# Second attention of a two-block kernel: one PE order for two items, output products ahead of the turns, turns four items behind, four buffers of weights

## The chip, the cores and the metric

One Trainium2 chip, of which the kernel uses one core. The metric is the device time of one execution in microseconds (us), here the median of 3 runs. Lower is better.

## The reference, cut to what matters

Two transformer blocks run one after the other on 512 tokens of width 1024. The change lies in the mixer of the second block. Its head outputs are made by softmax attention of several kinds:

```
proj = xn @ w_in                                 # queries, keys, values, gate logits
o_cmp = softmax(q @ kc.T + bias) @ vc            # 8 heads, 31 compressed blocks of keys
o_slc = selected_attention(q, ks, vs, ...)       # 8 heads; with 512 tokens every block is selected
o_win = banded_attention(q, kw, vw, window=512)  # 8 heads, causal
o_a = g[0] * o_cmp + g[1] * o_slc + g[2] * o_win
o_b = banded_attention(q_b, k_b, v_b, window=128, sinks)   # 8 other heads
out = concat(o_a, o_b) @ w_out
```

For one head and one block of 128 queries each branch is softmax(logits + bias) times a gate, times the values.

## The kernel before, in words

All matrix products of the weights are done in three products of rounded parts (hi times hi, lo times hi, hi times lo). A weight unit is loaded by SP (L1771, L1779), rounded by ACT (w_hi, L633), its rest is made by POOL (w_lo, L659), and TensorE (PE) uses it. The ring has six slots.

The second attention (`at2`) is a list of 96 items (`items2`). One item is one head, one branch, one block `i` of 128 queries. Groups 0 to 3 have 16 items each: for each `i` two branches (selected, window) of two heads, over (i+1)*128 keys. Groups 4 to 7 are the sliding window of 128 tokens: 8 items each, two heads for each `i`, over 128 keys (i = 0) or 256. Items n and n+1 (n even) are the two heads of one pair: same keys, same size.

The work on one item goes through these steps:

- **logits** (PE, L993) for both items of the pair, into three banks in turn; two matmul records for each matmul in fp32;
- **reduce** (DVE, L1148): adds the bias, writes the map into one of two buffers `L0`, and the row extreme;
- **exp** (ACT, L1093, for the sliding window also the sink, L1092) into the weights `W[:, n % 2]`, which are the tile `sq`;
- **scale** (DVE, L1170 and L1176, for the sliding window L1169, L1170, L1174): by one over the sum and the gate;
- **turn** (PE, L1045): transposes of the weights, 128 keys each;
- **copy** of the turned weights (ACT, L1101) into one of four slots of `O`;
- **heads** (PE, L1015): values times turned weights for the pair, in one PSUM bank; several branches of one `i` add up there;
- **moving the output out**: for groups 0 to 3 by DVE (`dve_heads_out`, L1258), for groups 4 to 7 by ACT (`act_heads_hi`, L1267) and then DVE (`dve_heads_lo`, L1274).

`pe_attn`, `act_attn` and `dve_attn` write out one loop over the item number for each engine; an engine runs its steps strictly in that order. In `pe_attn` one step of item n is: logits of n and n+1 (n even), half of the filling, turn of item n-2, the other half of the filling, heads of the pair n-5, n-4 (n odd). So on PE two items are: logits, 2 fills, turn, 4 fills, turn, 2 fills, heads. **Filling** is work that does not depend on the attention: the remaining projections (24 matmuls of 512 columns each, L1297), the first layer of the compression (L1348, L1350, L1352) and the first three output units of the mixer (L1286). The table `FILL2` says how many fill matmuls an item gets. Heads wait until the output of the pair before them has been moved out (`soft_heads`, the wait on `o_done`), also where the columns differ.

Everything else is hung on the loops as **hooks** with an item number (`hook(at2, engine, step, what)`): `act0` and `dve0` run at the start of a step, `act`, `dve` and `pe` at its end. Among them are ACT's rounding of the next weight unit (`act_next`), the windows of the compression (`pool_windows`, `act_windows`: ACT waits in its queue for POOL's windows), the gelu of the compression (`act_gelu`), the compressed softmax on DVE (`dve_cmp_*`), its products on PE (`pe_cmp_pv`, L1701, hooks at items 70, 72, 74, 76), their sums on DVE (`dve_cmp_add`, L1710, items 71, 73, 75, 77), and the split of the finished heads (`act_sum_hi`, items 78 to 81; `dve_sum_lo`, items 79 to 82).

`act_attn` at step n does exp of n-1, copy of n-2, then its hooks. `dve_attn` at step n does reduce of n, scale of n-1, then its hooks. After the loop PE goes on with the rest of the output product (`pe_wo_rest`) and the last feed-forward layer.

Of the kernel before, what the change touches and what calls it, by code (L numbers as in the profile page):

```python
# [39 lines left out]
P = 128  # L40
# [118 lines left out]

FILL2 = [4] * 48 + [6] * 4 + [0] + [6] * 4 + [0] + [3] * 8 + [0] + [3] * 8 + [0] + [3] * 8  # L160
FILL2 = FILL2 + [0, 0] + [4, 3] * 5 + [1] + [6, 6, 6]

# [45 lines left out]
def build(nc, weights, x_t, params, rows, table_t, bias_line, out_t):  # L208
    with ExitStack() as top:
# [70 lines left out]

        W, WT = sq, tmp
        line = O[0:N_DIFF, 0, 0:LINE]
        kpair = V[:, 1, 0:2, :]
# [10 lines left out]
        def LM(m, n):  # L294
            return (L0, L1)[m][:, n % 2, :]
# [539 lines left out]

        HEADS_PS = 5

        def item(items, **what):
# [131 lines left out]
        def item_bank(it):  # L970

            return ITEM_PS + it.n % (2 if it.kind == "soft" else 3)

        def pe_attn(pe, a, fill=None, per_item=()):
# [44 lines left out]

            for n in range(len(items) + (4 if a is at2 else 3)):  # L1020
                f = per_item[n] if n < len(per_item) else 0
                early, late = f if isinstance(f, tuple) else (f - f // 2, f // 2)
                for what in a.hooks["pe0"].get(n, []):
                    what(pe)
                it = items[n] if n < len(items) else None
                if it is not None and n in a.groups:
                    wait_evac(pe, a, it.group)
                if it is not None and (it.kind == "diff" or n % 2 == 0) and not ahead(n):
                    logits(n)
                run_fill(early)  # L1030
                if ahead(n + 1):
                    logits(n + 1)
                if 2 <= n < len(items) + 2:
                    it = items[n - 2]
                    if it.kind == "sb":
                        pe.wait_ge(a.s_read, it.map0 + 1)
                    else:
                        pe.wait_ge(a.comb, it.exps)
                    if it.kind == "soft":
                        if it.n >= 2:  # L1040
                            pe.wait_ge(a.wt_ready, it.n - 1)
                    elif it.n >= 3:
                        pe.wait_ge(a.o_done, it.n - 2)
                    for kb in range(it.nk // P):
                        mm = pe.transpose(PS[:, item_bank(it), bass.ts(kb, P)], W[:, it.n % 2, bass.ts(kb, P)], ident[:, :])  # L1045
                    mm.then_inc(a.turned, 1)
                run_fill(late)
                if a is at2:
                    if n >= 5 and n % 2 == 1:
                        soft_heads(n - 5)  # L1050
                elif n >= 3:
                    it = items[n - 3]
                    pe.wait_ge(a.wt_ready, it.n + 1)
                    for kb in range(it.nk // P):
                        mm = pe.matmul(PS[:, item_bank(it), 0:it.dv], WT[:, it.n % 2, bass.ts(kb, P)], it.v[kb],
                                       start=(kb == 0), stop=(kb == it.nk // P - 1))
                    mm.then_inc(a.pv_done, 1)
                for what in a.hooks["pe"].get(n, []):
                    what(pe)

        def act_attn(act, a, link, after):
            items = a.items
            for n in range(len(items) + (6 if a is at2 else 2)):
                for what in a.hooks["act0"].get(n, []):
# [14 lines left out]
                if 1 <= n < len(items) + 1 and items[n - 1].kind != "sb":  # L1079
                    it = items[n - 1]  # L1080
                    if it.kind != "diff" and it.n >= 2:
                        act.wait_ge(a.turned, it.n - 1)
                    act.wait_ge(a.s_read, it.map0 + len(it.maps))
# [6 lines left out]
                    else:  # L1090
                        if it.sink is not None:
                            act.activation(it.st[:, 5:6], it.sink, ACT.Exp, bias=it.st[:, 2:3], scale=-1.0)  # L1092
                        act.activation(W[:, it.n % 2, 0:it.nk], LM(0, it.n)[:, 0:it.nk], ACT.Exp,  # L1093
                                       bias=it.st[:, 2:3], scale=-1.0, accum_out=it.st[:, 4:5]).then_inc(a.exp_done, 1)
                if 2 <= n < len(items) + 2:
                    it = items[n - 2]
                    act.wait_ge(a.turned, it.n + 1)
# [13 lines left out]
        def dve_attn(dve, a, link, after):  # L1111
            items = a.items
            for n in range(len(items) + (6 if a is at2 else 4)):
                if n >= 4 and a is at1:
# [37 lines left out]
                if 1 <= n < len(items) + 1 and items[n - 1].kind != "sb":  # L1152
# [14 lines left out]
                    else:  # L1167
# [3 lines left out]
                        after(c)  # L1171
                        w = W[:, it.n % 2, 0:it.nk]
                        if it.gate is None:
# [577 lines left out]
        for p in range(8):  # L1751
            for i in range(TB):
                last = groups2[p] + (4 * i + 2 if p < 4 else 2 * i)
                if p < 4:
                    hook(at2, "dve", last + 6, dve_heads_out(p, i, last // 2))
                else:
                    hook(at2, "act0", last + 6, act_heads_hi(p, i, last // 2))
                    hook(at2, "dve", last + 6, dve_heads_lo(p, i))

# [505 lines left out]
```

## Time and profile before

| | |
|---|---|
| median of 3 runs | 1652.2 us (1651.65 to 1653.19) |
| profiled execution | 1651.5 us, of which 1649.7 us from the first to the last instruction |
| PE busy | 1615.0 us, 98% of the span |
| DVE, ACT, POOL busy | 44%, 41%, 46% of the span |
| second attention | from 1037.5 to 1244.3 us of the span |

The time of the profiled execution stands beside its span: 1.8 us lie outside the first and the last instruction. Matmuls are pipelined, so the duration of a matmul in the trace overlaps with that of the next; the cost of a run of matmuls is read from the start of its first to the start of the next run. "Idle before" is the time in which an engine had nothing to run, with what ended it.

### The profile page before, as it was taken

The numbers are of one execution on the slowest core, as the hardware profiler recorded it, in microseconds if no ns is written. First come the engines' busy times: TensorE is split into PE (matmuls) and PEld (weight loads), VectorE is DVE, ScalarE is ACT, GpSimd is POOL, SyncE is SP. The second block draws the span as 40 slices with busy tenths as digits, with TensorE's granted clock in tenths as the row PEclk, the third lists the DMA queues.
The fourth block names the chain that finished last, engine by engine and source line by source line (L and its number), as shares of the span: only waits on it lengthen the run. The fifth ranks groups of instructions, "written<-read, shape, count | busy, mean of one in ns | idle before, by whom it ended". The sixth has DMA issues, their size and how long they took to land.

```text
span 1649.7 us, 20890 instructions
## 1 busy us (share of the span) xinstructions
PE 1615.0 (98%) x8116; PEld 1316.0 (80%) x8116; DVE 718.4 (44%) x1368; ACT 675.7 (41%) x1195; POOL 761.3 (46%) x581
## 2 busy tenths in 40 slices
PE   9999999999999999999999999989999999999997
PEld 8787888888888888888888888766667888888886
DVE  7176747874443227222212225556773312112224
ACT  6356645543344235322223234556573422223322
POOL 7424454574445552744444553443114544444550
PEclk9999999999999999999999999999999999999999
DMA  5411102332323222332323222222002323223231
GB/s 204 147 52 52 52 1 102 128 100 93 102 90 102 95 97 76 103 103 90 102 91 101 98 94 98 82 76 67 27 27 90 102 90 102 92 100 99 94 103 51
DMA packets 49666, 147.35 MB, mean 89 GB/s; under 512 B 5152, under 2 KB 13728, under 8 KB 49568
## 3 DMA queue, kind: packets, MB, share of 16 engines
q1 hardware_dynamic: 48232, 143.39, 26.3%
q10 hardware_dynamic: 1336, 2.63, 0.5%
q8 instruction: 65, 1.06, 0.3%
q14 instruction: 33, 0.27, 0.1%
HBM read 142.84 MB, written 3.41 MB: 89 GB/s over the span
## 4 chain that ended last, share of the span: by engine, by line
PE 79%; DVE 3%; POOL 2%; ACT 2%; issue 1%; DMA 1%; SPq 0%; DVEq 0%; ACTq 0%; POOLq 0%
PE PS L597 20%; PE PS L598 20%; PE PS L599 20%; PE PS L1286 4%; PE PS L558 4%; PE PS L1297 2%; PE PS L566 2%; PE PS L993 2%; POOL w_lo L659 1%; PE PS L1015 1%; PE PS L1045 1%; DVE sq L1176 1%; DMA stage<-in_weights 1%; DVE L L1148 1%; PE PS L619 0%
## 5 line engine op out<-in xcount | busy, mean ns | idle before, releaser
L659 POOL TENSOR_TENSOR w_lo<-stage,w_hi 128x512 fp32r<-128x512 f32 x522 | 709.2, 1383 | 825.0 <-ACT w_hi L633 824.1
L633 ACT ACTIVATE w_hi<-stage 128x1024 fp32r<-128x1024 f32 x262 | 274.8, 1056 | 526.8 <-DMA stage<-in_weights 523.4
L597 PE MATMUL PS<-H_hi,w_hi 128*128 128x512 f32 x992 | 386.1, 389 | 0.4 <-DVE rcol L1495 0.4
L598 PE MATMUL PS<-H_lo,w_hi 128*128 128x512 f32 x992 | 386.0, 389 | 0.0
L599 PE MATMUL PS<-H_hi,w_lo 128*128 128x512 f32 x992 | 385.9, 389 | 0.0
L597 PEld LDWEIGHTS PS<-H_hi,w_hi 128*128 128x128 f32 x992 | 186.2, 188 | 39.4 <-DVE rcol L1495 0.7
L599 PEld LDWEIGHTS PS<-H_hi,w_lo 128*128 128x128 f32 x992 | 186.2, 188 | 38.8
L598 PEld LDWEIGHTS PS<-H_lo,w_hi 128*128 128x128 f32 x992 | 186.2, 188 | 38.5
L597 PE MATMUL PS<-A_hi,w_hi 128*128 128x512 f32 x528 | 205.6, 389 | 0.5 <-DVE A_lo L770 0.5
L598 PE MATMUL PS<-A_lo,w_hi 128*128 128x512 f32 x528 | 205.4, 389 | 0.0
L599 PE MATMUL PS<-A_hi,w_lo 128*128 128x512 f32 x528 | 205.4, 389 | 0.0
L785 DVE TENSOR_TENSOR conv<-PS,rstd 128x512 f32<-128x512 f32 x88 | 56.5, 685 | 341.2 <-PE PS L599 331.9
L770 DVE TENSOR_TENSOR A_lo<-A,A_hi 128x512 fp32r<-128x512 f32 x66 | 84.0, 1279 | 227.3 <-ACT A_hi L714 227.3
L597 PEld LDWEIGHTS PS<-A_hi,w_hi 128*128 128x128 f32 x528 | 99.1, 188 | 21.9 <-DVE A_lo L770 1.3
L599 PEld LDWEIGHTS PS<-A_hi,w_lo 128*128 128x128 f32 x528 | 99.1, 188 | 20.6
L598 PEld LDWEIGHTS PS<-A_lo,w_hi 128*128 128x128 f32 x528 | 99.1, 188 | 20.4
L795 DVE SCALAR_TENSOR_TENSOR conv<-tmp,par,conv 128x511 f32<-128x511 f32 (+1 forms) x88 | 78.2, 943 | 3.9 <-ACT conv L737 3.3
L1045 PE MATMUL PS<-ident,sq 128*128 128x128 f32 x336 | 62.5, 279 | 16.1 <-DVE sq L1176 11.8
L1297 PE MATMUL PS<-H_hi,w_hi 128*128 128x512 f32 x168 | 74.0, 440 | 0.3 <-DVE QB L956 0.3
L1045 PEld LDWEIGHTS PS<-ident,sq 128*128 128x128 f32 x336 | 42.2, 141 | 37.5 <-DVE sq L1176 19.3
L1297 PE MATMUL PS<-H_hi,w_lo 128*128 128x512 f32 x168 | 71.3, 424 | 0.0
L1297 PE MATMUL PS<-H_lo,w_hi 128*128 128x512 f32 x168 | 69.5, 413 | 0.0
(240 smaller groups left out, 2074.0 us busy)
## 6 DMA issues: line engine op xcount, KB each, us to landing
stage<-in_weights SPq DMA_DIRECT2D x254, 512.0 KB, 3.3
stage<-in_weights SPq DMA_DIRECT2D x32, 128.0 KB, 2.9
out_t<-Y SPq DMA_DIRECT2D x8, 256.0 KB, 2.0
X<-in_x_t SPq DMA_DIRECT2D x3, 512.0 KB, 7.7
bias_line<-bias_line ACTq DMA_DIRECT2D x1, 1270.0 KB
strip<-bias_line ACTq DMA_DIRECT2D x1, 1024.0 KB, 5.1
stage<-in_weights SPq DMA_DIRECT2D x2, 256.0 KB, 4.4
V<-QF SPq DMA_DIRECT2D x4, 128.0 KB, 2.7
```

The costliest lines, as they stand in the source:

```text
L558: pe.matmul(PS[:, j, :], w[:, (u0 + j) % RING, bass.ts(c, P)], H_hi[:, c, :], start=(k == 0 and w is w_hi), stop=False)
L597: pe.matmul(out, a, h_hi, start=first, stop=False, skip_group_check=skip)
L598: pe.matmul(out, a, h_lo, start=False, stop=False, skip_group_check=skip)
L599: return pe.matmul(out, b, h_hi, start=False, stop=last, skip_group_check=skip)
L633: act.activation(w_hi[:, slot, :], stage[:, slot, :], ACT.Copy).then_inc(hi_done, 1)
L659: lo = pool.tensor_tensor(w_lo[:, slot, cols], stage[:, slot, cols], w_hi[:, slot, cols].bitcast(F32), ALU.subtract)
L770: dve.tensor_tensor(A_lo[:, f % DEEP, :], A[:, f, :], A_hi[:, f % DEEP, :].bitcast(F32), ALU.subtract).then_inc(a_lo_done, 1)
L785: dve.tensor_tensor(z[j], PS[:, pair_bank(n) + j, :], rstd[:, :], ALU.mult).then_inc(zs, 1)
L795: dve.scalar_tensor_tensor(out=y, in0=z[j][:, 0:T - back], scalar=c, in1=y, op0=ALU.mult, op1=ALU.add).then_inc(conv_step, 1)
L1045: mm = pe.transpose(PS[:, item_bank(it), bass.ts(kb, P)], W[:, it.n % 2, bass.ts(kb, P)], ident[:, :])
L1286: mm = pe.matmul(PS[:, j, :], w[:, u % RING, cols], h, start=(g == 0 and x == 0), stop=(g == 7 and x == 2))
L1297: mm = pe.matmul(PS[:, bank, :], w[:, u % RING, bass.ts(k, P)], h[:, k, :], start=(k == 0 and x == 0), stop=(k == KC - 1 and x == 2))
```

## The change

PE's loop for the second attention goes by blocks of two items, n and n+1. In a block come: logits of n and n+1, heads of the pair n-6, turns of n-4 and n-3, then all fills of the block in one run, then the PE hooks of both items. The weights get four buffers (the two halves of `sq` and the two of `tmp`) in the place of two. ACT's copy of the turned weights follows four items behind (`LAG`) in the place of two, and its exp waits for the turn of the item four before. ACT moves the heads of the sliding window out at the end of step last+6 (before: at its start), DVE at step last+7 (before: last+6). `FILL2` is written anew with the same 366 fills: 8 for a block of two, then 12, 6, 0, 6, 0, 0, 7, 6.

```diff
--- before.py
+++ after.py
@@ -157,8 +157,9 @@
 TURN_ORDER = [[c if kind == "diff" else 4 + c for kind, c in GROUPS1], list(range(8))]
 
 
-FILL2 = [4] * 48 + [6] * 4 + [0] + [6] * 4 + [0] + [3] * 8 + [0] + [3] * 8 + [0] + [3] * 8
-FILL2 = FILL2 + [0, 0] + [4, 3] * 5 + [1] + [6, 6, 6]
+FILL2 = [8] * 24 + [12] * 4 + [6] * 8 + [0] + [6] * 4 + [0, 0]
+FILL2 = FILL2 + [7] * 6 + [6, 6]
+FILL2 = [f for block in FILL2 for f in (0, block)]
 
 
 def fill2_steps(name):
@@ -279,6 +280,9 @@
             hid = sb("hid", [P, 2, 2, 2 * NCMP], ctx=scope)
 
         W, WT = sq, tmp
+
+        def soft_weights(it):
+            return (sq, tmp)[it.n % 4 // 2][:, it.n % 2, 0:it.nk]
         line = O[0:N_DIFF, 0, 0:LINE]
         kpair = V[:, 1, 0:2, :]
 
@@ -834,6 +838,7 @@
             return [slice(a, min(a + width, nk)) for a in range(0, nk, width)]
 
         HEADS_PS = 5
+        LAG = {"at1": 2, "at2": 4}
 
         def item(items, **what):
             items.append(Item(**what))
@@ -1017,7 +1022,41 @@
                                        stop=(kb == blocks - 1 and (x.add or x.gate is None)))
                 mm.then_inc(a.pv_done, 1)
 
-            for n in range(len(items) + (4 if a is at2 else 3)):
+            def turn(it):
+
+                if it.kind == "sb":
+                    pe.wait_ge(a.s_read, it.map0 + 1)
+                else:
+                    pe.wait_ge(a.comb, it.exps)
+                if it.kind == "soft":
+                    if it.n >= 2:
+                        pe.wait_ge(a.wt_ready, it.n - 1)
+                elif it.n >= 3:
+                    pe.wait_ge(a.o_done, it.n - 2)
+                w = soft_weights(it) if it.kind == "soft" else W[:, it.n % 2, 0:it.nk]
+                for kb in range(it.nk // P):
+                    mm = pe.transpose(PS[:, item_bank(it), bass.ts(kb, P)], w[:, bass.ts(kb, P)], ident[:, :])
+                mm.then_inc(a.turned, 1)
+
+            if a is at2:
+                for n in range(0, len(items) + 6, 2):
+                    both = (n, n + 1)
+                    for what in [w for x in both for w in a.hooks["pe0"].get(x, [])]:
+                        what(pe)
+                    if n < len(items):
+                        if n in a.groups:
+                            wait_evac(pe, a, items[n].group)
+                        logits(n)
+                    if n >= 6:
+                        soft_heads(n - 6)
+                    if 4 <= n < len(items) + 4:
+                        turn(items[n - 4])
+                        turn(items[n - 3])
+                    run_fill(sum(per_item[x] for x in both))
+                    for what in [w for x in both for w in a.hooks["pe"].get(x, [])]:
+                        what(pe)
+                return
+            for n in range(len(items) + 3):
                 f = per_item[n] if n < len(per_item) else 0
                 early, late = f if isinstance(f, tuple) else (f - f // 2, f // 2)
                 for what in a.hooks["pe0"].get(n, []):
@@ -1031,24 +1070,9 @@
                 if ahead(n + 1):
                     logits(n + 1)
                 if 2 <= n < len(items) + 2:
-                    it = items[n - 2]
-                    if it.kind == "sb":
-                        pe.wait_ge(a.s_read, it.map0 + 1)
-                    else:
-                        pe.wait_ge(a.comb, it.exps)
-                    if it.kind == "soft":
-                        if it.n >= 2:
-                            pe.wait_ge(a.wt_ready, it.n - 1)
-                    elif it.n >= 3:
-                        pe.wait_ge(a.o_done, it.n - 2)
-                    for kb in range(it.nk // P):
-                        mm = pe.transpose(PS[:, item_bank(it), bass.ts(kb, P)], W[:, it.n % 2, bass.ts(kb, P)], ident[:, :])
-                    mm.then_inc(a.turned, 1)
+                    turn(items[n - 2])
                 run_fill(late)
-                if a is at2:
-                    if n >= 5 and n % 2 == 1:
-                        soft_heads(n - 5)
-                elif n >= 3:
+                if n >= 3:
                     it = items[n - 3]
                     pe.wait_ge(a.wt_ready, it.n + 1)
                     for kb in range(it.nk // P):
@@ -1060,7 +1084,8 @@
 
         def act_attn(act, a, link, after):
             items = a.items
-            for n in range(len(items) + (6 if a is at2 else 2)):
+            lag = LAG[a.name]
+            for n in range(len(items) + (8 if a is at2 else 2)):
                 for what in a.hooks["act0"].get(n, []):
                     what(act)
                 if n < len(items) and items[n].kind == "sb":
@@ -1078,8 +1103,8 @@
                     act.activation(z, z, ACT.Ln, bias=1.0).then_inc(a.pre_done, 1)
                 if 1 <= n < len(items) + 1 and items[n - 1].kind != "sb":
                     it = items[n - 1]
-                    if it.kind != "diff" and it.n >= 2:
-                        act.wait_ge(a.turned, it.n - 1)
+                    if it.kind == "soft" and it.n >= 4:
+                        act.wait_ge(a.turned, it.n - 3)
                     act.wait_ge(a.s_read, it.map0 + len(it.maps))
                     if it.kind == "diff":
                         for m in range(2):
@@ -1090,10 +1115,10 @@
                     else:
                         if it.sink is not None:
                             act.activation(it.st[:, 5:6], it.sink, ACT.Exp, bias=it.st[:, 2:3], scale=-1.0)
-                        act.activation(W[:, it.n % 2, 0:it.nk], LM(0, it.n)[:, 0:it.nk], ACT.Exp,
+                        act.activation(soft_weights(it), LM(0, it.n)[:, 0:it.nk], ACT.Exp,
                                        bias=it.st[:, 2:3], scale=-1.0, accum_out=it.st[:, 4:5]).then_inc(a.exp_done, 1)
-                if 2 <= n < len(items) + 2:
-                    it = items[n - 2]
+                if lag <= n < len(items) + lag:
+                    it = items[n - lag]
                     act.wait_ge(a.turned, it.n + 1)
                     if it.kind == "soft":
                         if it.n >= 4:
@@ -1110,7 +1135,7 @@
 
         def dve_attn(dve, a, link, after):
             items = a.items
-            for n in range(len(items) + (6 if a is at2 else 4)):
+            for n in range(len(items) + (8 if a is at2 else 4)):
                 if n >= 4 and a is at1:
                     it = items[n - 4]
                     dve.wait_ge(a.pv_done, it.n + 1)
@@ -1169,7 +1194,7 @@
                             after(link(dve.tensor_scalar(it.st[:, 4:5], it.st[:, 4:5], it.st[:, 5:6], None, ALU.add)))
                         c = link(dve.reciprocal(it.st[:, 6:7], it.st[:, 4:5]))
                         after(c)
-                        w = W[:, it.n % 2, 0:it.nk]
+                        w = soft_weights(it)
                         if it.gate is None:
                             dve.tensor_scalar(w, w, it.st[:, 6:7], None, ALU.mult).then_inc(a.comb, 1)
                         else:
@@ -1754,8 +1779,8 @@
                 if p < 4:
                     hook(at2, "dve", last + 6, dve_heads_out(p, i, last // 2))
                 else:
-                    hook(at2, "act0", last + 6, act_heads_hi(p, i, last // 2))
-                    hook(at2, "dve", last + 6, dve_heads_lo(p, i))
+                    hook(at2, "act", last + 6, act_heads_hi(p, i, last // 2))
+                    hook(at2, "dve", last + 7, dve_heads_lo(p, i))
 
 
         @block.sync
```

## Rows read from the trace of the kernel before

**Rows 1.** The chain that ended last (start, us, what): its piece after the second attention.

```profile
1244.38 12.52 PE PS L1286 x54
```

**Rows 2.** Busy us over ten stretches, 1037.5 to 1244.31: their sum.

```profile
sum 206.81, PE 190.02 PEld 137.14 DVE 139.65 ACT 129.28 POOL 57.48; mean PE 19.00 PEld 13.71 DVE 13.97 ACT 12.93 POOL 5.75
```

**Rows 3.** PE's groups of instructions, 1040 to 1245: the turns.

```profile
L1045 PE MATMUL PS<-ident,sq 128*128 128x128 f32 x216 | 41.3, 282 | 16.1 <-DVE sq L1176 11.8 <-DVE sq L1174 3.7
```

**Rows 4.** PE's timeline (start, duration): two items, 1068.94 to 1073.32, without a wait.

```profile
1068.94 0.49 PE L993 MATMUL PS<-K_f,QF 64*128 64x128 f32 x4
1069.36 0.50 PE L1297 MATMUL PS<-H_lo,w_hi 128*128 128x512 f32 x1
1069.70 0.39 PE L1297 MATMUL PS<-H_hi,w_lo 128*128 128x512 f32 x1
1069.93 0.60 PE L1045 MATMUL PS<-ident,sq 128*128 128x128 f32 x4
1070.28 0.48 PE L1297 MATMUL PS<-H_hi,w_hi 128*128 128x512 f32 x1
1070.60 0.40 PE L1297 MATMUL PS<-H_lo,w_hi 128*128 128x512 f32 x1
...
1071.96 0.40 PE L1297 MATMUL PS<-H_hi,w_lo 128*128 128x512 f32 x1
1072.29 1.09 PE L1015 MATMUL PS<-O,V 128*64 128x128 f32 x16
1073.32 0.49 PE L993 MATMUL PS<-K_f,QF 64*128 64x128 f32 x4
```

**Rows 5.** PE's timeline: a turn of one transpose, then another run of transposes, no fill between.

```profile
1181.27 0.33 PE L1045 MATMUL PS<-ident,sq 128*128 128x128 f32 x1
1181.44 0.60 PE L1683 MATMUL PS<-ident,L 128*128 128x128 f32 x4
```

**Rows 6.** The longest wait: ACT and PE in the timeline, then a stretch's busy times and PEclk.

```profile
1104.42 1.03 ACT L1529 ACTIVATE kp_hi<-scratch 128x992 fp32r<-128x992 f32 x1 [3.29 <-POOL scratch L1523]
...
1107.94 0.48 PE L1045 MATMUL PS<-ident,sq 128*128 128x128 f32 x1 [3.50 <-DVE sq L1176]
...
1108.00:1111.00 3.00, 3.00 (x10) 2.04 (x12) 1.44 (x8) 1.28 (x6) 0.00 (x0) 0.56 0.00 0
```

**Rows 7.** Timeline where heads of the sliding window wait for DVE's lower half.

```profile
1214.88 0.28 DVE L1274 TENSOR_TENSOR T_lo<-PS,T_hi 128x128 fp32r<-128x128 f32 x1
...
1215.22 0.66 PE L1015 MATMUL PS<-O,V 128*64 128x128 f32 x8 [0.23 <-DVE T_lo L1274]
...
1215.81 0.71 PE L993 MATMUL PS<-B_f,QB 64*128 64x128 f32 x8
```

**Rows 8.** Timeline of ACT, PE and DVE for one sliding-window item, 1223.95 to 1225.65.

```profile
1223.95 0.28 ACT L1267 ACTIVATE T_hi<-PS 128x128 fp32r<-128x128 f32 x1 [0.45 <-PE PS L1015]
1224.12 0.29 ACT L1092 ACTIVATE stat<-row,stat 128x1 f32<-128x1 f32 x1
...
1224.31 0.50 ACT L1093 ACTIVATE sq<-L,stat 128x256 f32<-128x256 f32 x1
...
1224.71 0.19 ACT L1093 ACTIVATION_READ_ACCUMULATOR sq<-L,stat 128x1 f32 x1
1224.83 0.38 PE L1045 MATMUL PS<-ident,sq 128*128 128x128 f32 x2
1224.93 0.21 DVE L1169 TENSOR_SCALAR stat<-stat 128x1 f32<-128x1 f32 x1 [0.22 <-ACT sq L1093]
...
1225.24 0.38 ACT L1101 ACTIVATE O<-PS 128x256 f32<-128x256 f32 x1 [0.35 <-PE PS L1045]
...
1225.38 0.35 DVE L1174 TENSOR_SCALAR sq<-sq,stat 128x256 f32<-128x256 f32 x1
1225.65 0.28 DVE L1274 TENSOR_TENSOR T_lo<-PS,T_hi 128x128 fp32r<-128x128 f32 x1
```

**Rows 9.** DVE's groups of instructions, 1040 to 1245: the sums of the compressed branch.

```profile
L1710 DVE TENSOR_TENSOR O<-PS,O 128x512 f32<-128x512 f32 x4 | 2.7, 683 | 0.0
```

## The prediction

> **What bounds the kernel now.** I read the page's busy times first, then the busy times by stretch, PE's waits, and the timelines of PE, ACT and DVE inside the second attention. PE is busy for 98% of the span, and for 190.0 of the 206.8 us of the attention that the change rewrites; DVE, the next, has 139.7 there [rows 2]. So the stage is bound by PE's own list, and what can be won is what PE waits or starts anew in it. Nearly all its waits stand in one place: the turns, idle for 16.1 us until DVE has scaled the weights [rows 3]. What comes after the attention starts from PE's own output matmuls [rows 1], so what is won or lost in the stage should reach the end.
>
> **What is removed.** A turn of item n-2 stands today less than two items behind its logits; in the new order two items more lie between, and four buffers let exp and scale run that far ahead. So the turns should find their weights ready:
> - the waits themselves, 16.1 us [rows 3];
> - around each: the fill ahead of a waiting run costs 0.33 us, like the last one ahead of heads, where one that runs straight into a turn costs 0.23 [rows 4], and the turn starts some 0.05 later. With 18 such places (counted in the timeline) that is 2.7; bounds 0 and 2.7, and I take 2.7, because the 0.33 is seen at each;
> - after the longest wait the granted clock is 0.56 for 3.0 us, so mostly at 1.2 GHz and not 2.4 [rows 6]. That costs 3.0 x 0.44 = 1.3.
>
> Together 20.1 us.
>
> **What is moved on PE.** I lay out one pair with 8 fills from the trace [rows 4]. Before: logits 0.42; fills 0.34 + 0.23; turn of four 0.35; fills 0.32 + 3 x 0.23; turn 0.35; fills 0.32 + 0.33; heads 1.03; in sum 4.38, as the two logits starts show. Now the fills are one run, 0.34 + 6 x 0.23 + 0.33 = 2.05 in place of 2.23: 0.18 less. But the turns lose the fill under which their first transpose was loaded: behind a fill a run of four costs 0.35, while a single transpose followed by another run costs 0.17 [rows 5], so four in front of another run cost about 0.17 + 3 x 0.11 = 0.50, and the second run some 0.06 more than before, 0.41. That is 0.21 more. The balance is +0.03 for each of 48 pairs: I take nothing. The ends are -0.2 (the second turn and the first start as today) and +0.15 (both turns at 0.52), so -10 to +7 us over the stage. This is the largest unknown.
>
> No DMA, no matmul and no pass of ACT or DVE is added or dropped, the 366 fills stay 366, and hooks of SP's loads and POOL's rests move by one item at most; POOL has 57 us of work in 207 [rows 2], which covers that. I cost it at nothing.
>
> **What is late next.** Heads now stand *ahead* of the turns in PE's list, directly behind the logits. Whatever heads wait for, both turns and the whole run of fills queue behind it; today they are the last entry of their pair. Heads wait for two things: the copies of the turned weights (ACT), which have now only the fills and the logits as cover, and the output of the pair before (ACT's upper half, then DVE's lower half).
>
> *The long wait stays.* ACT waits 3.3 us in its queue for POOL's windows, at item 32 [rows 6]; that hook hangs where it hung. The copy of item 29 is now behind it in ACT's queue, and the heads of 28 need it. Between 0 and today's 3.5 us I take 2.9, near the upper end, since the chain from ACT's rounding over POOL to ACT is untouched and only a copy instead of a scale follows. The clock's 1.3 stays with it: 4.2 us given back.
>
> *The sliding window becomes a ring.* There the heads of a pair wait for DVE's lower half of the pair before, as one place shows now [rows 7]. In the new order one turn of the ring is: heads 0.59, and from DVE's end to the next heads 0.06 [rows 7]; from the first transpose to ACT's copy 0.41, the copy 0.38, upper half to sink 0.17, to exp 0.19, to its sum 0.40, the sum 0.19 and 0.03 to DVE; 0.45 to the scale, 0.27 to the lower half, which takes 0.28 [rows 8]. Sum 3.42 us. PE's own block (256 keys) is logits 0.64 (x8 is 0.22 above the 0.42 of x4), heads 0.59, turns 0.48, and 6 fills 1.59 [rows 4, 7]: 3.3 us, with 7 fills 3.5. So with 7 fills the ring hides. It does not in the eight blocks of items 70 to 84: in seven of them DVE does a pass of 0.68 [rows 9] (a sum of the compressed branch, or the lower half of finished heads) between the scale and the lower half, 4.1 us; in three of those (70, 74, 76) that pass waits for products that stand behind the fills, which take 1.03 like the 16 records of heads [rows 4], 4.7 us. In sum 3 x 4.7 + 4 x 4.1 + 3.4 = 33.9. PE's own eight blocks, with fills 6, 0, 6, 6, 6, 6, 0, 0 and the products in the first four, are 4.3 + 2.7 + 4.3 + 4.3 + 3.3 + 3.3 + 1.7 + 1.7 = 25.6. Given back: 8.3 us; bounds 0 (today's loop) and 12.
>
> *Smaller ones.* ACT's gelu and table loads near item 50 stand ahead of copies as the windows do, and DVE is crowded by the compressed softmax (items 58 to 66). No row prices them in the new order; they lie between 0 and the 12.6 us that all waits but the longest make today [rows 3, 6]. I take 4.4, a third, since the turns have a pair more of slack and only heads feel ACT.
>
> **Sum.** -20.1 + 0 + 4.2 + 8.3 + 4.4 = **-3.2 us** on the profiled execution's 1651.5 us, which lies 0.7 under the median of 1652.2; from the median: **1649.0 us**. About 0.2% (3.3 us) is what a measurement of this kernel can tell from no change, so the forecast lies on that bound.
>
> **The rivals.**
> 1. *The ring decides throughout (slower).* Place: heads in the sliding window. It decides once a turn of the ring passes the 3.5 us of a block with 7 fills. Each of its hand-overs is measured once, in a calm stretch; were the bare ring 4.2 us, the eight blocks would pay 0.8 more each and the five with 7 fills 0.7: +10, so about 1659; half of that gives 1654. For it: heads already wait there for DVE [rows 7]. Against: only 0.23 us.
> 2. *The new order gives back little (faster).* If rounding, gelu and compressed softmax hide in the extra pair, and the ring costs 5, 20.1 - 4.2 - 5 = 11 us are won: 1641. For it: DVE and ACT are busy for only 68% and 63% of the stage [rows 2].
> 3. *Starts are hidden everywhere (faster).* If PE loads the next transpose under whatever runs, the balance of a pair is -0.2 and the stage wins 10 us more: 1639. Rows 5 speak against it: 0.17 us for one transpose where a fill had hidden all but 0.02. The Trainium skill, "TensorE: Matmul & The Clock Gate", section "Step-by-step: what each phase is for", says that PE pulls a weight load ahead of matmuls in flight, so that the next tile loads while this one runs; the trace bears that out behind a fill and not between two waits.
> 4. *The wait only changes its name (same).* ACT's copies take over from DVE's scale for the whole first part, as heads have less cover than turns had: the 10 us won there come back, about 1652.
> 5. *The buffers do not free the turns (same).* The maps in `L0` still have two buffers and DVE's reduce waits on them, so exp may run no farther ahead than today: 1652.
>
> **How the numbers follow.** Forecast 0.45 (its own range -9 to +1), rival 1 0.18, rival 2 0.17, rival 3 0.05, rival 4 0.12, rival 5 0.03. Faster by over 0.2%: 0.24 of the forecast, rivals 2 and 3: 0.46. Within: 0.21 of the forecast, 0.08 of rival 4 and rival 5: 0.32. Slower: rival 1 and 0.04 of rival 4: 0.22. The range goes from rival 2 and a little of rival 3's way (1639) to most of rival 1 (1658); the forecast alone holds 1643 to 1653.
>
> **What would show it.** Right: the turns' idle time falls from 16.1 to under 4 us; heads show waits, on ACT's copies near items 34 and 52 and on DVE's lower half for items 70 to 84; a pair with 8 fills and 512 keys takes about as long as today; PEclk dips once, as today. Wrong: the same idle time at the turns (rival 5), heads waiting for ACT all through groups 0 to 3 (rival 4), a ring above 3.5 us also with 7 fills (rival 1), or four transposes at 0.35 us behind another turn (rival 3).

## The result, and the profile after

| | before | after |
|---|---|---|
| median of the runs, us | 1651.99 (1651.65 to 1653.19) | 1642.33 (1640.92 to 1643.64) |
| ratio, 95% interval | | 0.994 (0.9923 to 0.9957) |
| span of the profiled execution, us | 1649.7 | 1640.5 |
| second attention, first logits to the last heads' end, us | 206.8 | 196.8 |
| idle time before turns there, us | 16.1 | 0.0 |
| idle time before heads there, us | 0.4 | 13.0 |

The kernel became 9.7 us faster; the forecast was 3.2. The sign and the range held, the size did not: the time lies just below the 1643 to 1653 us that were given to the forecast alone. Nearly all of it comes from the second attention: 206.8 - 196.8 = 10.0, of which 6 fills (48 of the output matmuls lie in the stretch, and 54 did) are 1.4 us that now come later; 0.7 more is won behind it, in a wait for POOL that fell from 1.7 to 1.0.

TensorE's groups in the stretch, by line and shape; the columns are instructions, busy time and mean, then the idle time before them and what ended it:

```profile
L1020 PE MATMUL PS<-O,V 128*64 128x128 f32 x432 | 35.3, 291 | 13.0 <-DVE T_lo L1299 8.3 <-ACT O L1126 4.6
...
L1038 PE MATMUL PS<-ident,tmp 128*128 128x128 f32 x112 | 18.8, 301 | 0.0
L1038 PE MATMUL PS<-ident,sq 128*128 128x128 f32 x104 | 16.6, 286 | 0.0
```

The turns (L1038, from four buffers under two names) do not wait once: [rows 3] had 16.1 us. The waits have moved to the heads (L1020). The view of waits counts them; the columns are total, times, longest:

```profile
PE PS L1020 <- DVE T_lo L1299: 8.3, 9, 1.7
PE PS L1020 <- ACT O L1126: 4.6, 3, 3.0
PE PS L1322 <- DVE QB L961: 0.7, 1, 0.7
```

The 8.3 is the ring of the sliding window, and 3.0 of the 4.6 the windows; 1.4 is the gelu. One pair with eight fills and 512 keys, on TensorE's timeline (start, duration to the modelled end of the last), to be held against [rows 4]:

```profile
1065.03 0.49 PE L998 MATMUL PS<-K_f,QF 64*128 64x128 f32 x4
1065.45 0.88 PE L1020 MATMUL PS<-O,V 128*64 128x128 f32 x12
1066.26 1.09 PE L1038 MATMUL PS<-ident,sq 128*128 128x128 f32 x8
1067.11 0.48 PE L1322 MATMUL PS<-H_lo,w_hi 128*128 128x512 f32 x1
...
1069.14 0.49 PE L998 MATMUL PS<-K_f,QF 64*128 64x128 f32 x4
```

The eight transposes take 0.85 us (1066.26 to 1067.11), and the pair 4.11 with 12 heads, so 4.33 with the 16 that [rows 4] has (four heads are 0.22 there), against 4.38.

The windows' stall, on ACT's timeline and then on PE's, answers to [rows 6]:

```profile
1097.03 1.03 ACT L1554 ACTIVATE kp_hi<-scratch 128x992 fp32r<-128x992 f32 x1 [3.07 <-POOL scratch L1548]
```
```profile
1099.07 1.98 PE L1020 MATMUL PS<-O,V 128*64 128x128 f32 x16 [3.03 <-ACT O L1126]
```

Last the granted clock (the column before the DMA share) in three stretches, with each engine's busy time ahead of it:

```profile
1099.00:1102.60 3.60, 3.53 (x25) 3.23 (x25) 2.52 (x7) 0.78 (x3) 1.41 (x1) 0.50 0.02 5
1102.60:1104.50 1.90, 1.90 (x7) 1.51 (x6) 0.51 (x2) 1.38 (x6) 0.00 (x0) 0.50 0.00 0
1210.90:1214.00 3.10, 3.09 (x12) 2.44 (x13) 1.97 (x10) 1.74 (x8) 0.00 (x0) 0.53 0.00 0
```

The clock stays at its lower level for 5.5 us after the windows, longer than before, and falls a second time at 1211, behind blocks without fills in which the heads waited 1.0 to 1.7 us each. The forecast had one dip.

### The profile page after: what moved, and what is told of

Same layout as the page of the kernel before. It is cut to its first block, busy times and chain, and to the rows that moved or that the text cites. A ratio compares the mean times of both kernels' runs of the same rounds, so it can differ in the third digit from the quotient of the medians.

```text
span 1640.5 us, 20888 instructions
## 1 busy us (share of the span) xinstructions
PE 1609.8 (98%) x8116; PEld 1320.8 (81%) x8116; DVE 715.4 (44%) x1368; ACT 671.4 (41%) x1195; POOL 760.5 (46%) x581
## 4 chain that ended last, share of the span: by engine, by line
PE 80%; DVE 3%; ACT 1%; POOL 1%; issue 1%; DMA 1%; SPq 0%; DVEq 0%; ACTq 0%; POOLq 0%
PE PS L601 20%; PE PS L602 20%; PE PS L603 20%; PE PS L1311 4%; PE PS L562 4%; PE PS L1322 2%; PE PS L570 2%; PE PS L1020 2%; PE PS L1038 1%; PE PS L998 1%; POOL w_lo L663 1%; DMA stage<-in_weights 1%; DVE L L1173 0%; PE PS L623 0%; PE PS L625 0%
## 5 line engine op out<-in xcount | busy, mean ns | idle before, releaser
L789 DVE TENSOR_TENSOR tmp<-PS,rstd 128x512 f32<-128x512 f32 x44 | 28.4, 686 | 88.8 <-PE PS L603 85.8
L1126 ACT ACTIVATE O<-PS 128x256 f32<-128x256 f32 (+3 forms) x96 | 38.8, 404 | 54.3 <-PE PS L1038 54.1
```

Source lines behind the costliest of these rows:

```text
L789: dve.tensor_tensor(z[j], PS[:, pair_bank(n) + j, :], rstd[:, :], ALU.mult).then_inc(zs, 1)
L1126: act.activation(turned_weights(it)[:, 0:it.nk], PS[:, item_bank(it), 0:it.nk], ACT.Copy).then_inc(a.wt_ready, 1)
```

## The experiments

Each ratio is to the kernel before, run on the same chip in the same job (medians 1651.9 to 1653.5 us). Two ratios can be compared to about 0.0015. A block is one turn of TensorE's loop (two items); its length is the distance between the starts of its logits and the next ones. The expectations count one block more from 26 on, because one record of logits stands apart in the trace; I give the items.

### Is it the run of filling, or the lag?

**e_split** takes the run apart and keeps the rest:

```diff
+                    f = sum(per_item[x] for x in both)
+                    run_fill(f // 4)
                     if 4 <= n < len(items) + 4:
                         turn(items[n - 4])
+                    run_fill(f // 2)
+                    if 4 <= n < len(items) + 4:
                         turn(items[n - 3])
-                    run_fill(sum(per_item[x] for x in both))
+                    run_fill(f - f // 4 - f // 2)
```

> The changed kernel with its filling taken apart again: in each block a quarter of the filling after the output products, then the first item's turns, half of the filling, the second item's turns, the last quarter. Lag of four, four weight buffers and everything else stay. Theory of the prediction (the turns' waits are what goes, the order of the work on TensorE is worth about nothing): 1640 to 1645 us, idle before turns still under 1 us, a pair with eight fills and 512 keys within 0.05 us of the 4.1 us that it takes now. Rival (putting the filling into one run gave some 6 of the 9.7 us, by fewer starts after a change of kind): 1647 to 1650 us, the turns still not waiting, and the pair 0.1 to 0.2 us longer.

Measured: 0.9982 (0.9973 to 0.9991), some 7 us above the changed kernel. The time is the rival's, the reason is not: the pair shown above takes 4.16 us (1065.23 to 1069.39) against 4.11, and blocks 1 to 16 together 0.5 us more. The turns wait 0.0. What grew are other waits and the clock's dips behind them:

```profile
PE PS L1020 <- DVE T_lo L1303: 8.3, 9, 1.7
PE PS L1020 <- ACT O L1130: 6.3, 5, 3.6
PE PS L1326 <- DVE QB L961: 1.9, 2, 1.6
```
```profile
1137.74 1.09 PE L1020 MATMUL PS<-O,V 128*64 128x128 f32 x16 [2.04 <-ACT O L1130]
1138.76 0.80 PE L1326 MATMUL PS<-H_hi,w_hi 128*128 128x512 f32 x1
```

The first fence is the view of waits, the second the timeline behind the gelu (items 52 and 53): the heads wait 2.04 us instead of 1.37, and the fill behind them takes 0.59 from start to start where 0.32 is usual: the clock has fallen, as it had not after 1.37. That block takes 10.2 us, and 7.9 in the changed kernel.

**e_turns_late** keeps one run and puts it ahead of the turns, so the changes of kind stay as few:

```diff
+                    run_fill(sum(per_item[x] for x in both))
                     if 4 <= n < len(items) + 4:
                         turn(items[n - 4])
                         turn(items[n - 3])
-                    run_fill(sum(per_item[x] for x in both))
```

> The changed kernel with one run of filling as it is, but ahead of the block's turns instead of behind them; lag of four and buffers stay, and the changes of kind on TensorE are as many as in the changed kernel. Theory (what the split filling lost is ScalarE's lead: turns that come later in a block make the copies late, and what stands behind the copies in ScalarE's queue too): blocks 1 to 16 within 0.1 us of the changed kernel's, but longer stalls behind the windows (3.0), the gelu (1.4) and at the evacuations, and a longer ring from block 37 on, since ScalarE's upper half stands behind the copies: ratio 0.998 to 1.010. Rival (the split filling lost by its starts): ratio within 0.002 of the changed kernel's 0.994.

Measured: 1.0199 (1.0184 to 1.0214), 43 us above the changed kernel. The direction is the theory's, the size is not: I had the copies late only at three known places, and they are late nearly everywhere from block 3 on. The waits of the whole stage, here from 1037 to 1276:

```profile
PE PS L1020 <- DVE T_lo L1299: 20.6, 15, 2.8
PE PS L1020 <- ACT O L1126: 19.3, 22, 4.1
```
```profile
1071.54 0.60 ACT L1126 ACTIVATE O<-PS 128x512 f32<-128x512 f32 x1 [2.77 <-PE PS L1038]
1072.03 0.39 ACT L1118 ACTIVATE sq<-L,stat 128x128 f32<-128x128 f32 x1
```

Heads wait 14.7 us more for copies than in the changed kernel and 12.3 more in the ring, and the mean granted clock of the stage is 0.94 (0.97 there). The second fence is ScalarE's timeline: it stands 2.77 us before a copy whose turn comes at the block's end, and then has two copies and two exponentials to do before the next block's heads. So where the turns stand in a block is worth more than everything else in this change: with the filling *behind* them, the copies have it as cover.

**e_old_order** has the whole old order inside a block, with the lag and the buffers of the changed kernel; `soft_heads(n - 6)` stands at the block's end, and the head outputs hang at `last + 8`.

> The changed kernel with the whole order of the kernel before inside a block: logits, a quarter of the filling, the first item's turns, half of the filling, the second item's turns, the last quarter, output products at the end; head outputs one block later, as they stood to the products before. Only the lag of four, the four buffers and the table of the filling stay. Theory (the turns' waits go by the lag alone, and the order inside a block is worth 0.05 us a block in starts and some 5 us in stalls): turns wait under 1 us; products at a block's end leave ScalarE's copies a third of a block more than in the first split, so the stalls near the windows, the gelu and the evacuations are not longer than there: ratio 0.996 to 0.9985. Rival (most of the gain was the order): ratio 0.9995 or more with turns that do not wait.

Measured: 0.9966 (0.9952 to 0.998), in the theory's range. (Its profiled execution, from which the rows are, took 1652.1 us, the longest of five; the median is 1647.6.) The lag, the buffers and the new table of fills, which was not tried apart, win 5.6 us; the order, with the stalls that hang on it, about 4. The turns' 16.1 us are gone here as well (0.8 is left), and 14 us stand elsewhere:

```profile
PE PS L1020 <- DVE T_lo L1303: 5.2, 4, 2.1
PE PS L1020 <- DVE O L1287: 4.5, 8, 1.5
PE PS L1326 <- DVE QB L961: 2.6, 2, 1.9
PE PS L1326 <- DVE B_f L961: 1.7, 1, 1.7
PE PS L1038 <- ACT O L1130: 0.8, 1, 0.8
```

**e_lag2** goes the other way: the new order, `LAG` of two, `soft_heads(n - 4)`, `turn(items[n - 2])` and `turn(items[n - 1])`, head outputs two steps earlier.

> The changed kernel with turns of the two items just before the block's own (two and one behind) and output products of the pair before that; copies and head outputs two steps earlier; one run of filling and four weight buffers stay. Theory (the lag of four is what takes the turns' waits away): the second turn waits for a scaling that VectorE can do only after the logits of this very block, some 1 to 1.5 us after them, with 1 us of output products beside it: 0.3 to 1 us of wait in each of some 36 blocks, 1655 to 1680 us, idle before turns over 10 us. Rival (the buffers and the order are enough): turns wait under 3 us, 1642 to 1646 us.

Measured: 1.0129 (1.0115 to 1.0143), as the theory had it. The turns wait for both forms of DVE's scaling, in 38 places, 23.5 us in all:

```profile
PE PS L1038 <- DVE tmp L1201: 8.7, 12, 2.0
PE PS L1038 <- DVE sq L1201: 8.2, 15, 1.6
...
PE PS L1038 <- DVE sq L1199: 4.2, 6, 1.2
...
PE PS L1038 <- DVE tmp L1199: 2.4, 5, 0.8
```

**e_lag2_late** has the same lag of two, but heads six behind and the run of filling ahead of the turns.

> The changed kernel with the run of filling ahead of the turns, and turns two and one items behind, output products six behind as now. So the lag in items is the old one, but 1.5 to 3 us of filling lies between a block's logits and its turns. Theory (what the turns need is work of TensorE between logits and turn; four items of lag are one way to get it): turns wait under 1 us where a block has six or more fills and 0.5 to 1.5 us in each of the blocks without filling (some seven), 1643 to 1650 us. Rival (only the lag in items does it): turns wait over 10 us, 1652 us or more.

Measured: 1.0175 (1.0161 to 1.0189). The theory fell, and the rival's two numbers came: the turns wait 10.2 us, and the time is far over 1652. Its reason holds by half, since with the same lag the turns of e_lag2 wait more than twice as long; yet this kernel is slower still. The largest waits of the stage are elsewhere:

```profile
PE PS L1020 <- DVE T_lo L1299: 18.1, 14, 2.8
PE PS L1038 <- DVE sq L1201: 6.4, 8, 2.8
PE PS L1322 <- DVE B_f L961: 3.8, 1, 3.8
```

The ring has grown as in e_turns_late, but no heads wait for a copy here, and fills wait 6.6 us for DVE to move projections out of PSUM (3.8 of it in the third line). ScalarE's waits for turns, here and in the changed kernel:

```profile
ACT O L1126 <- PE PS L1038: 103.4, 52, 5.4
```
```profile
ACT O L1126 <- PE PS L1038: 54.1, 40, 3.6
```

ScalarE's queue stands on the late turns, and what is behind the copies, exponentials and upper halves, comes late. That this is what makes the ring and the fills wait is my reading; no run takes it apart. I had counted TensorE's work between logits and turn, and not what waits in ScalarE's queue behind the turn.

### Are the three stalls what the forecast said?

**e_lo_early** moves DVE's lower half ahead of its step's other work, so that the ring no longer stands behind it:

```diff
-                    hook(at2, "dve", last + 7, dve_heads_lo(p, i))
+                    hook(at2, "dve0", last + 7, dve_heads_lo(p, i))
```

> The changed kernel with VectorE's lower half of the sliding-window heads moved to the start of its step, ahead of that step's reduction, scaling and of the compressed part's addition. Theory (the ring of output products, ScalarE's upper half and VectorE's lower half is held up by what stands ahead of it in VectorE's queue): waits of output products for VectorE fall from 8.3 us to 1 to 3 us, the second dip of the clock near 1211 us goes, 1635 to 1638.5 us. Rival (the ring itself decides, about 3.4 us a pair, or reductions that are now later make the turns wait): within 1.5 us of 1642.3 us.

Measured: 0.9907 (0.9893 to 0.992), 5 us below the changed kernel. The ring's 8.3 us become 0.7; the theory holds for the ring. But behind the two blocks without fills the logits of items 84 and 86 now wait for DVE's reductions, 2.7 us, and the clock, which was to stay up there, falls all the same (0.50 from 1204.0 to 1210.8):

```profile
PE PS L1020 <- ACT O L1126: 4.8, 4, 3.0
PE PS L998 <- DVE stat L1173: 2.7, 2, 1.8
...
PE PS L1020 <- DVE T_lo L1299: 0.7, 1, 0.7
```

**e_windows** moves the rounding of the second windows two items down ScalarE's queue:

```diff
-            hook(at2, "act", at + 1, act_windows(s))
-            hook(at2, "pool", at + 2, pool_windows_lo(s))
+            hook(at2, "act", at + 1 + 2 * s, act_windows(s))
+            hook(at2, "pool", at + 2 + 2 * s, pool_windows_lo(s))
```

> The changed kernel with ScalarE's conversion of the second windows, and GpSimd's lower half behind it, two items later in their queues; nothing else. Theory (that conversion stands in ScalarE's queue ahead of the copies that the output products of block 17 wait for, and GpSimd delivers its windows some 3 us late): the 3.0 us wait of output products near 1099 us and the stretch at half clock behind it go, block 17 takes 4.1 to 4.6 us instead of 10.0, ratio to the kernel before 0.990 to 0.9915 (the changed kernel: 0.994). Rival (something else is late right behind it, or the fills that need the second windows now wait): over 0.9925.

Measured: 0.9915 (0.99 to 0.993). Block 17 takes 4.32 us instead of 10.0, as the theory has it: 3.0 of wait and 2.7 of slow clock are gone, and the stretch's clock is 1.00:

```profile
1094.00:1106.00 12.00, 11.95 (x107) 9.33 (x105) 9.61 (x25) 7.13 (x23) 6.83 (x5) 1.00 0.19 50
```

Of these 5.7 us some 1.5 are lost again, 0.8 in a longer dip at items 86 and 87 and 0.8 in the wait for POOL behind the attention (1.8).

**e_early_win** has both edits.

> The changed kernel with both edits: VectorE's lower half of the sliding-window heads at the start of its step, and the second windows' conversion two items later. Theory (the two stalls lie in different stretches, so the gains add): ratio 0.9865 to 0.989. Rival (what is won early is lost to the weights' conversions or the reductions behind): 0.9895 or more.

Measured: 0.9882 (0.9865 to 0.9898), in the theory's range: the gains add.

**e_best** spreads the last 24 fills as well:

```diff
-FILL2 = [8] * 24 + [12] * 4 + [6] * 8 + [0] + [6] * 4 + [0, 0]
+FILL2 = [8] * 24 + [12] * 4 + [6] * 8 + [0] + [4] * 6
```

> As the kernel with both edits, and the last 24 fills of the projections spread as four in each of six blocks instead of six in each of four with two empty blocks behind. Theory (in the empty blocks VectorE's reductions are what is late, 2.7 us of waits of logits and one dip of the clock): those waits fall under 1 us, and the ratio is 0.001 to 0.002 below that of the kernel with both edits. Rival (VectorE's work over these blocks is fixed, so the waits only move to the blocks that lost two fills): within 0.0007 of it.

Measured: 0.9866 (0.9851 to 0.9881), 3.1 us below e_early_win in the same job (1630.4 and 1633.5). The waits of logits fall from 3.1 to 0.4 and the second dip is gone. The same 20 us in e_early_win and in e_best, one fence each:

```profile
1196.00:1216.00 20.00, 16.92 (x115) 12.53 (x116) 15.49 (x66) 12.53 (x52) 2.53 (x2) 0.83 0.08 22
```
```profile
1196.00:1216.00 20.00, 18.87 (x141) 13.43 (x139) 16.46 (x74) 14.19 (x58) 2.59 (x2) 1.00 0.10 27
```

**e_swap_early_win** puts the turns ahead of the heads, on top of both edits.

> As the kernel with both edits, with the turns ahead of the output products in each block. Theory of the prediction (the ring counts the turns into the time between output products and ScalarE's upper half; with the ring no longer late their order is worth nothing): within 0.001 of the kernel with both edits. Rival (ScalarE's copies come 1 us earlier, so the products' waits for ScalarE after the gelu, 1.6 us, shrink too): 0.001 to 0.002 lower.

Measured: 0.9903 (0.9889 to 0.9918), 3.3 us *above* e_early_win. Both were wrong. The wait behind the gelu is gone, as the rival had it, but most blocks grow by 0.1 to 0.2 us, and the timeline shows where:

```profile
1066.09 1.09 PE L1038 MATMUL PS<-ident,sq 128*128 128x128 f32 x8
1067.11 0.88 PE L1020 MATMUL PS<-O,V 128*64 128x128 f32 x12
```

Eight transposes with heads behind them take 1.02 us from start to start, and 0.85 with a fill behind them.

**e_best_split** takes e_best's filling apart as e_split does.

> The kernel with three edits (lower halves first, second windows later, last fills spread; 0.9866) with the filling of each block taken apart as in the first split. Theory (a split costs 0.05 us a block in starts, the rest of its price is stalls that now have more slack): ratio 0.988 to 0.990. Rival (starts cost some 0.15 us a block): 0.9905 or more with no added stall, blocks 2 to 16 longer by 0.1 us or more each.

Measured: 0.991 (0.9893 to 0.9926), 0.001 above the theory's range and with the rival's time, though not for its reason. Blocks 2 to 8 and 15 to 17 take 0.04 to 0.09 us more, those with the small matmuls (9 to 14) the same; from 28 on it is 0.05 each, about 1.7 us over the stage. The other 5.5 us are waits (8.0 against 4.8 in the stage) and the gelu's block, 10.2 us again with the lower clock. The stalls were not shortened by the slack that I had expected.

**e_best_gelu** puts ScalarE's gelu behind the second copy: `hook(at2, "act", at + 2, act_gelu)`.

> The kernel with three edits, with ScalarE's gelu behind the second item's copy of its block instead of ahead of it. Theory (the output products of block 27 wait 1.4 us for a copy that stands behind the gelu and its two table loads of 1.28 us): that wait goes, ratio 0.9855 to 0.986. Rival (the exponentials that are now behind the gelu make the scalings and so the turns of the next block late): within 0.0005 of 0.9866.

Measured: 0.9855 (0.9841 to 0.987), 1628.64 us: the theory's edge. The step from e_best's 0.9866 is smaller than the 0.0015 to which two ratios compare; what shows it is the block, which falls from 7.94 to 6.47 us, its wait to nothing. This is the fastest version: 24.6 us below the kernel before, and some 14 below the changed one.

## Why the prediction was right in sign and small in size

**What is removed** was right. The idle time at the turns went from 16.1 to 0.0, by the lag (e_lag2) with its four buffers; that two buffers would not do was not tried, since with a lag of four the exponentials would wait for turns that stand behind them. The starts around were sized too low: I took 2.7 us for 18 places. In the kernel before, the distances from the last fill to a turn add up to some 18.1 us above the bare spacing, of which the trace shows 13.8 as idle: 4.3 are unshown, and a turn after a wait runs some 0.06 slower over four transposes in about 20 places. That makes 5.5.

**What is moved on PE** is the step that failed: its balance of +0.03 us a pair, taken as nothing. The mis-sized number of the layout is the second run of turns, set at 0.41 us. Of the eight transposes of the pair shown above the first four take 0.49 (laid out: 0.50), and the second four 0.36, no more than behind a fill. Their weight loads (PEld) and they themselves, from the second four on:

```profile
1066.65 0.47 PEld L1038 LDWEIGHTS PS<-ident,sq 128*128 128x128 f32 x4
1066.75 0.60 PE L1038 MATMUL PS<-ident,sq 128*128 128x128 f32 x4
```

The load starts 0.10 us ahead of its matmul, under the first run, though the program waits between the two. The 0.06 that I read off [rows 5] is paid by a first transpose behind logits or heads, not by a second run. So eight take 0.85 us and not 0.91, the run of fills 2.03 and not 2.05, and a pair with eight fills is 0.05 shorter than before, not 0.03 longer. Taking the filling apart costs about 1.7 us over the stage for this reason (e_best against e_best_split). Against the kernel before the starts are worth more, since its small blocks change kind often; in 15 places one fill stands alone between a turn and heads and takes 0.41 us, where one inside a run takes 0.23:

```profile
1188.01 0.48 PE L1297 MATMUL PS<-H_hi,w_lo 128*128 128x512 f32 x1
1188.42 0.44 PE L1015 MATMUL PS<-O,V 128*64 128x128 f32 x4
```

For the order and the table of fills together I estimate 3.4 us, from all distances between neighbouring starts in the two traces, those with a wait or a slow clock put at their usual length. And the step looked at TensorE's starts alone. The order also decides by what it does to ScalarE: turns ahead of the filling give the copies the whole run as cover. That is worth some 5 us of stalls against the split (e_split, e_best_split) and most of the 43 us against turns behind the run (e_turns_late). The prediction said that copies "have now only the fills and the logits as cover" and counted it as a loss; it is the cover that makes the order work.

**The long wait stays**: right in place and size, 2.9 forecast and 3.0 measured, with ScalarE's queue as the cause (e_windows). The clock was not: I carried over 1.3 us, and 5.5 us at half speed cost 2.7. The second dip, some 1.5 us, was not foreseen.

**The ring**: 8.3 forecast, 8.3 measured. Single turns of it, read between the starts of heads (1178.27, 1182.71, 1186.50 and so on to 1210.91), are 4.4, 3.8, 4.7, 4.4, 4.3, 4.3, 3.6 and 3.2, against 4.7, 4.1, 4.7, 4.7, 4.1, 4.1, 4.1 and 3.4; the sum, 32.6, is 1.3 below mine, so the agreement of the total is in part luck. With 7 fills it hides, but for one wait of 0.53. That DVE's own order made it long, and not the hand-overs, e_lo_early shows.

**Smaller ones**: 4.4 forecast, 1.4 + 0.2 + 0.7 = 2.3 measured. The third that I took of today's waits was a guess; no row priced it.

**The sum**: -16.1 - 5.5 for the turns, -0.7 for the few waits of heads and fills before, -3.4 for the starts by order and table, +3.0 + 8.3 + 2.3 of waits, some 2 for starts around these 13 waits (0.16 each), +2.9 of clock and -0.7 for POOL: about -7.8 of the 9.2 us by which the span fell. The rest stays open. The forecast was too small by its zero for the order on TensorE (3.4 us), by the starts around waits (2.8) and by the smaller ones (2.1); the clock and the starts around the new waits, which it did not have, took some 5 back.

**The rivals.** The ring did not decide throughout. The second, that the new order gives back little, came nearest in time (1641) but for the wrong reason: the ring cost all that I had given it. The third is true in part, and its sign came: four transposes behind another turn take 0.36 us. But behind heads the first four still take 0.49, so a pair gained 0.05 and not 0.2. The rule that this rival drew on is in the Trainium skill, "TensorE: Matmul & The Clock Gate", section "Step-by-step: what each phase is for": a weight load is pulled ahead of matmuls in flight. The trace agrees between the two runs of turns, where the load starts 0.10 us ahead, so the prediction's "not between two waits" misread [rows 5] (there too the second run's load starts 0.11 us ahead, at 1181.33); it does not behind heads, where the first transpose's load starts with its matmul, at 1066.26. Copies did not take over from scalings (three waits, 4.6 us), and the buffers did free the turns. Of the signs of being right, idle time at turns, heads near items 34 and 52 and the ring came as written; the clock dipped twice.

## What to carry to other kernels

When an engine works through a fixed list, place each step by what its result sets off on the other engines: here the step whose product another queue must digest belonged ahead of the filling, with the filling as its cover. A wait that vanishes from one group of instructions should be looked for at the next place where queues meet; here three small moves (a lower half first, a rounding two items later, a gelu behind a copy) and an evenly spread filling won another 14 us on top of the change. Price a queue by everything behind the waiting entry, not by the entry alone.

## What the runs showed of the hardware that I had not expected

- The trace understates short waits: a fill's modelled end lies 0.16 us behind the next possible start, so a turn that came 0.16 us late shows no idle time, and each shown wait is 0.16 too short (18.1 us of delay at the turns before, 13.8 of it shown).
- The granted clock fell to its lower level after waits of 2.04 us (e_split) and 3.03 us, and did not after 1.37, nor after 1.60 (e_split, at 1171.27). It also fell, to 0.53, after four waits of 1.0 to 1.7 us between 1198.4 and 1210.9, the last three with no fill between them, and in e_lo_early at 1204.0, behind waits of only 0.9 and 0.7 us among such blocks. In e_best, where these blocks have fills, it stayed at 1.00. So the longest single wait did not tell whether it would fall.
- What follows a run of transposes sets its price: 0.85 us for eight ahead of a fill, 1.02 ahead of the heads (e_swap_early_win). The rows of weight loads show the difference: the fill's load starts with the last transpose (1067.08), that of the heads 0.20 us behind its start (1067.11 against 1066.91).
